# A pitch of 17 KB instead of 16 KB between weight rows in memory

## The edit

On the host, 256 zero words are put behind each row of `ada1` and `wmid`, so that the rows start 17,408 bytes apart instead of 16,384; `ada1` becomes 4 x 128 x 4352 and `wmid` 12 x 128 x 4352. The kernel reads the first 4096 words of each row, as before, into the same places. `win`, the gathered table, the order of the loads and all computing stay.

```diff
+PITCH = 4096 + 256
...
                 if n in ADA:
-                    sp.dma_start(slot[:, :], ada1[n // 2]).then_inc(in_piece[n], 16)
+                    sp.dma_start(slot[:, :], ada1[n // 2, :, 0:4096]).then_inc(in_piece[n], 16)
...
                 else:
-                    sp.dma_start(slot[:, 0:4096], wmid[n - 8]).then_inc(in_piece[n], 16)
+                    sp.dma_start(slot[:, 0:4096], wmid[n - 8, :, 0:4096]).then_inc(in_piece[n], 16)
...
+    ada1, wmid = (np.concatenate([w, np.zeros((len(w), 128, PITCH - 4096), np.float32)], 2) for w in (ada1, wmid))
```

## The program it belongs to

```python
mod = (silu(c) @ w_ada + b_ada)            # 6 x 1024 modulation columns: shift, scale, gate, twice
h = normalize(x) * (1 + scale1) + shift1
proj = h @ w_in + b_in                     # 1024 x 2560
mix = concat(fourier(proj), attention(proj)) @ w_out + b_out          # 1024 x 1024
x = layer_norm(alpha * x + (1 + gate1) * mix)
h = normalize(x) * (1 + scale2) + shift2
q = h @ w_peer_q                           # 1024 x 1024, picks 16 experts for each of 8 heads
ffn = sum over picked experts of gate * gelu(h . u_e) * v_e           # rows of peer_uv
x = layer_norm(alpha * x + (1 + gate2) * ffn)
```

## The kernel as it stood

| | us |
|---|---|
| time, median of 3 runs (lowest to highest) | 252.97 (252.9 to 253.88) |
| the profiled execution's own time | 253.18 |
| its span, slowest core (all cores) | 251.4 (249.0 to 251.4) |
| PE busy, DVE busy, POOL busy, ACT busy | 155.0, 144.5, 67.5, 49.0 |

### Profiler output for the unedited kernel

One profiled execution on the slowest core, in us unless ns is written; L12 is line 12 of the kernel. 1 busy time (PEld: TensorE's weight loads), 2 busy tenths in 40 slices (PEclk: granted clock), 3 DMA queues, 4 the chain that ended last, 5 costly groups with the idle time before them and its releaser, 6 DMA issues.

```text
span 251.4 us, 3065 instructions; the slowest of 8 cores (249.0 to 251.4 us)
## 1 busy us (share of the span) xinstructions
PE 155.0 (62%) x1178; PEld 89.6 (36%) x1178; DVE 144.5 (57%) x339; ACT 49.0 (19%) x99; POOL 67.5 (27%) x78
## 2 busy tenths in 40 slices
PE   5779999589876988899756450643333333333341
PEld 2248976467655774575424120000000000000010
DVE  0386468794978165615205998855454455454564
ACT  2242350503224032420213003100000000000030
POOL 1388530803308000000001740442223223340000
PEclk9999999979997797999997657555555555555555
DMA  6999999999999999999999999999999999999910
GB/s 166 300 312 311 353 330 346 344 332 326 364 334 341 349 334 340 336 339 334 347 338 344 328 352 338 321 323 352 344 343 330 339 353 330 349 344 336 326 74 21
DMA packets 9104, 79.98 MB, mean 318 GB/s; under 512 B 1017, under 2 KB 1145, under 8 KB 1922
## 3 DMA queue, kind: packets, MB, share of 16 engines
q1 hardware_dynamic: 4176, 46.19, 55.0%
q0 software_dynamic: 4896, 33.56, 39.0%
q10 hardware_dynamic: 18, 0.04, 0.1%
HBM read 79.65 MB, written 0.13 MB: 317 GB/s over the span
## 4 chain that ended last, share of the span: by engine, by line
DMA 40%; DVE 25%; PE 21%; issue 6%; ACT 5%; POOL 1%; SPq 0%; POOLq 0%; DVEq 0%; ACTq 0%
DMA experts<-peer_uv,ids 19%; DMA slot<-wmid 10%; DMA experts<-peer_uv,late_ids 9%; PE PS L840 7%; DVE acc L528 4%; DMA packed<-pack 3%; DVE experts L738 3%; PE PS L826 3%; DVE win_lo L534 2%; PE PS L896 2%; PE PS L818 2%; DVE hT_lo L578 2%; PE PS L1030 2%; PE PS L762 1%; ACT hnT L396 1%
## 5 line engine op out<-in xcount | busy, mean ns | idle before, releaser
L1030 PE MATMUL PS<-experts,wsel 128*32 128x256 f32 x256 | 34.6, 634 | 60.2 <-DVE wsel L741 57.7
L738 DVE CUSTOM_DVE_ANT_0 experts<-experts,PS 128x1024 f32<-128x1024 f32 x32 | 39.0, 1220 | 31.5 <-DMA experts<-peer_uv,ids 30.6
L358 POOL DMA_INDIRECT experts<-peer_uv,ids x30 | 28.3, 944 | 105.3 <-DVE ids L709 55.0
L1030 PEld LDWEIGHTS PS<-experts,wsel 128*32 128x32 f32 x256 | 6.5, 140 | 88.3 <-DVE wsel L741 88.3
L346 POOL TENSOR_TENSOR win_lo<-slot,win_hi 128x1024 fp32r<-128x1024 f32 x8 | 20.1, 2511 | 34.7 <-ACT win_hi L406 34.5
L840 PE MATMUL PS<-win_hi,hT_hi 128*128 128x512 f32 x48 | 22.5, 468 | 6.7 <-DVE win_lo L534 6.0
L896 PE MATMUL PS<-slot,csilr 128*32 128x256 f32 x256 | 19.0, 450 | 7.0 <-DMA slot<-wmid 7.0
L478 ACT ACTIVATE act_w<-dots 128x1 f32<-128x1 f32 x32 | 6.5, 203 | 81.5 <-DVE dots L738 81.5
L528 DVE SCALAR_TENSOR_TENSOR acc<-slot,csil,acc 128x512 f32<-128x512 f32 x28 | 21.1, 752 | 1.0
L840 PE MATMUL PS<-win_hi,hT_lo 128*128 128x512 f32 x48 | 21.4, 446 | 0.0
L840 PE MATMUL PS<-win_lo,hT_hi 128*128 128x512 f32 x48 | 21.1, 439 | 0.0
(11 more groups left out here) (194 smaller groups left out, 203.0 us busy)
## 6 DMA issues: line engine op xcount, KB each, us to landing
slot<-wmid SPq DMA_DIRECT2D x11, 2048.0 KB, 24.9
slot<-win SPq DMA_DIRECT2D x8, 1280.0 KB, 36.5
slot<-ada SPq DMA_DIRECT2D x4, 2048.0 KB, 33.1
slot<-wmid SPq DMA_DIRECT2D x2, 1024.0 KB, 22.7
hn<-x SPq DMA_DIRECT2D x1, 1024.0 KB, 7.3
skT<-skt SPq DMA_DIRECT2D x1, 512.0 KB, 24.0
experts<-peer_uv,ids POOLq DMA_INDIRECT x30, 24.1
packed<-pack SPq DMA_DIRECT2D x1, 436.0 KB, 8.6
```

The source lines that it names most:

```text
L358: pool.indirect_dma_start(expert(n), None, peer_uv, bass.IndirectOffsetOnAxis(ap=ids[:, n:n + 1], axis=0))\
L738: dve.tensor_tensor_reduce(out=u, in0=u, in1=PS[:, 2048:3072], scale=1.0, scalar=0.0, op0=ALU.mult, op1=ALU.add, accum_out=dots[:, n:n + 1 ...
L1030: last = mm(quad(2, 0, j), wsel3[:, n, :], expert_v(n)[:, QC * j:QC * j + QC], start=n == 0, stop=n == GATHERS - 1)
```

## On the chip

Change in run time: -0.77%.

| | before | after |
|---|---|---|
| time, median of 7 runs each (lowest to highest), us | 253.23 (252.42 to 254.2) | 251.39 (251.03 to 251.75) |
| profiled execution, slowest core's span (all cores), us | 251.4 (249.0 to 251.4) | 249.3 (247.3 to 249.3) |
| first gather issued, mean of 8 cores, us | 135.22 | 133.37 |

The ratio after to before is 0.9923, with a 95% interval of 0.9904 to 0.9943: 0.8% faster, 1.84 us between the medians. The gain is complete when the gathers begin: the first one is issued 1.85 us earlier, and the mean span of the cores falls by 1.8 us (250.4 to 248.6).

The account below looks back on a forecast made before the run. The prediction took the kernel as bound by its loads from first to last; an unchanged load rate and nothing else changing on the path summed to 0 us. It forecast 252.8 us, range 251.4 to 254.2 us.

Parts of the forecast that it names:

- That the loads bound the kernel and a saving moves the end nearly one for one: Whole kernel: DMA engines busy nine tenths or more of nearly all slices, so time saved per byte moves the end nearly equally.
- That a 16 KB row pitch costs nothing: Loads of 16 modulation and square-weight pieces, 33.6 MB, 98 us of DMA time: same rate expected at 17 KB.
- Nothing else lies on the path that changes: 0 us: Whole path: bytes read, run length, order, slots and compute stay; only row starts in memory change, so 0 us.
- Comparing mean rates: Square weights 341 GB/s, scattered gathers 336, mixed stretch 347: square weights not clearly slower than gathers, so no bank pile-up.
- The faster rival (251.3 us): Padded weight loads run at the mixed stretch's 347 GB/s, saving 1.7 us of 98; faster by over 0.5% had chance 0.17.

## Looking back

### Why the prediction was wrong

The change took 251.39 us instead of 253.23, ratio 0.9923 (0.9904 to 0.9943). The forecast was no change, 252.8 us with a range from 251.4, so the time came out just below the range and clearly on the faster side, to which 0.17 had been given. (The sum itself, 0 us on 252.97, gives 252.97; nothing was said for the other 0.2 us.)

**That the loads bound the kernel and a saving moves the end nearly one for one: right in the main.** DMA engines are busy 0.98 to 1.00 in the windows before and after. The last signal of the query weights came 2.39 us earlier, the first gather 1.85 us earlier (135.22 to 133.37 us), and the mean span of the cores is 1.8 us shorter. So about three quarters went through. Before, six of eight cores waited for that load, after, two; on the other six the load was there when the products needed it, and the computing ahead of them set the time.

**That a 16 KB row pitch costs nothing: right, with one open end.** With the padding words moved behind the whole arrays, so that rows and pieces lay exactly as in the kernel before, the kernel gained as much (ratio 0.9944) as with the full change on the same chip (0.9941). The open end is a pitch of 32 KB, which had the gain with arrays of 16 and 48 MiB (0.9901). The Trainium skill (DMA: Bandwidth & Descriptors, Latency and other measured facts) lists copies that lose much of their rate at row pitches of 512 KiB and more, and names aliasing of memory channels as an inference. At the 16 KB pitch here no such loss shows, with 341 GB/s against 336 for scattered gathers.

**"Nothing else lies on the path that changes: 0 us": the step that failed.** The padding also changed the sizes of two arrays, from 8 and 24 MiB to 8.5 and 25.5 MiB, and the prediction took the change as one of row starts alone. This is the main cause of the measured outcome: the same words put as unread tails behind each array, with rows and pieces as before, gave 251.33 us beside 252.42 (ratio 0.9944, 0.9924 to 0.9963), and the full change 251.34 us on the same chip. Tails that made the sizes 16 and 32 MiB gave nothing (1.0014, 0.9994 to 1.0035), and tails of 64 KiB a small gain (0.9967, 0.9948 to 0.9987). So it isn't enough that arrays grow or move; by how much decides. A tail may also move what is laid out behind it, and the size isn't fully separated from that: padding the modulation weights alone, which should move the input and square weights as the full change did, gained nothing (0.9991, 0.9967 to 1.0016), but the arrays behind the square weights were not tried by themselves.

**Comparing mean rates missed how the time arrives.** The prediction compared 341, 336 and 347 GB/s and concluded that the square weights were not slowed. Mean rates over 16 DMA engines don't show that these drift apart. At the second half of the query weights the engines' last signal came 5.05 us after the first before and 2.99 us after; the mean signal came 0.87 us earlier, the last, which PE waits for, 2.39 us. On one core the idle time of PE ahead of the last query products fell from 2.89 us to nothing. So 1.52 of the 2.39 us are less drift. The other 0.87 us go with a higher rate (340.4 to 343.1 GB/s as the mean of the cores in the stretch from 45 to 105 us), and it isn't shown that the change caused it: chips differ as much (means of 339 to 340 GB/s on two and 343 to 344 on the third), and on each of them kernels with and without the gain agree within about 1 GB/s. On the third the mean signal came at 125.82 us with the change, 126.01 with the tails and 125.97 with only the modulation weights padded, which gained nothing; the last came at 127.59, 127.54 and 128.41.

The spread goes with the time in the padding experiments: 2.9 to 3.4 us where the ratio was 0.990 to 0.994, 4.3 to 4.9 us where it was 0.997 to 1.001. Within the second group it doesn't order them: 4.29 us with the 64 KiB tails (0.9967) and 4.30 us with only the modulation weights padded (0.9991). Each spread is of one execution, and it matters only where the load comes after the computing: in two of these profiles, cores with a granted clock of 0.77 from 45 to 125 us (0.87 to 0.96 on the others) began their query products at 129.8 to 131.2 us, 1.5 to 3.1 us after the whole load had landed.

**The faster rival (251.3 us) met the size for another reason.** It raised the rate of the 33.6 MB from 341 to 347 GB/s for a pitch off the power of two. A pitch of 32 KB, a power of two, gave the gain as well (0.9901, 0.9865 to 0.9938), at 340.0 GB/s. And the 347 GB/s of the mixed stretch was the highest of the eight cores before, which ran from 322 to 347 with a mean of 336.5; core 0, for the same 18 us:

```profile
core 0: us, PE busy (x) PEld busy (x) DVE busy (x) ACT busy (x) POOL busy (x), PEclk, DMA share, GB/s
24.00:42.00 18.00, 18.00 (x82) 15.10 (x83) 11.31 (x17) 6.57 (x8) 6.51 (x7) 1.00 0.99 322
```

**What stays open.** Why array sizes matter was not shown. One reading, a guess, fits most of the runs: if each core has its own copy of every array and the copies of two cores on the same memory stand a round distance apart, two cores that stream the same array nearly in step keep meeting on the same part of the memory. That two cores share a memory stack is stated by the Trainium skill (HBM Reference, Specifications (TRN2)); no run here shows it. Padding one array seems to change the drift mainly in that array's own loads, and moving the data inside arrays of 16 and 32 MiB changed little (0.9983, 0.996 to 1.0006), as this reading would have it. But addresses can't be seen in the trace, a run with one core of each pair alone wasn't made, and the 32 KB pitch speaks against the simple form: its arrays of 16 and 48 MiB are round and yet had the gain. Whether wider rows help there on their own, or whether 48 MiB is simply another distance than 32, wasn't tried. Nor can it be excluded that at 17 KB the pitch adds a little: on one chip the whole change and the tails alone have nearly the same ratio (0.9941 and 0.9944), but each interval reaches 0.2% either way.

### What to carry to other kernels

A padding experiment has two effects, on the spacing inside an array and on the array's size; put the same words behind the array as a control before crediting the pitch. In a kernel that streams from memory on all cores, array sizes that are whole multiples of 8 MiB are worth a try with an odd tail: here 0.5 MiB and 1.5 MiB of unread words, with rows, order and computing unchanged, gave 0.6%. And look at when the last DMA engine delivers a load, not only at GB/s: with the engines busy throughout, the last part of a load still came 2.95 us after the mean of its sixteen signals before, and 1.43 us after it with the change.

### What the runs showed of the hardware

- The 16 signals of a load, read as those of the core's 16 DMA engines (the trace gives no engine numbers), drift apart and the lag adds up: 1.9 us between first and last at the first modulation piece (16 us into the kernel), 3.2 us at 59 us, 5.05 us at 130 us. The amount depends on the sizes of arrays in memory, or on the places that go with them: 2.94 us at 128 us with tails of 0.5 and 1.5 MiB, 4.77 us at 130 us with tails of 8 MiB.
- Equal packets of 16 KB take unequal times: between 68 and 115 us the standard deviation was 0.240 us before, 0.222 and 0.208 with the change (profiled twice), 0.202 with tails of 0.5 and 1.5 MiB, 0.234 with tails of 8 MiB, and 0.223 with only the modulation weights padded, at means of 0.76 to 0.77 us.
- Padding one array seems to change mainly the drift in its own loads. From the fourth modulation piece to the query weights the spread grew by 1.85 us before, by 0.83 us with only the square weights padded, and by 1.90 us with only the modulation weights padded; each is one profiled execution.
- Rows of 16 KB at a pitch of 32 KB streamed no slower than abutting ones: 340.0 GB/s from 45 to 105 us beside 340.4 before, and a ratio of 0.9901 (0.9865 to 0.9938) to the kernel before.
